# Sums over a head's channels as four 64x64 products in different quadrants of TensorE, beside three moved pieces of order

### What does this kernel compute?

```python
h = rmsnorm(x, norm_g)
aq, ak, av, ao, ai, af, bq, bk, bv, cq, ck, cv, gates = jnp.split(h @ w_in, IN_SPLITS, axis=-1)
...
bq = rmsnorm(heads(bq, B_HEADS), b_qk_g[0])        # 8 heads of 64 channels
bk = rmsnorm(heads(bk, B_HEADS), b_qk_g[1])
...
cq = rmsnorm(cq.reshape(Bn, S, C_HEADS, 2, C_DQK), c_qk_g[0])   # 8 half heads of 64 channels
ck = rmsnorm(ck.reshape(Bn, S, C_HEADS, 2, C_DQK), c_qk_g[1])
...
x = x + token_mixers(...)      # three mixers, gates, output projection
x = x + hier_moe(rmsnorm(x, norm2_g), ...)   # 32 experts, top 2 of a group
```

### What does the change do?

The sum over a head's channels becomes four products of 64 rows by 64 columns with ones, 256 tokens each: rows 0 to 63 to partitions 0 to 63 and rows 64 to 127 to partitions 64 to 127 for the first 256 columns, into `sum_ps`, and crosswise for the second 256, into the bank of the piece that was squared. For this TensorE waits until that bank has been read, and the piece that next uses it waits for `rs_ready`. ScalarE's Ln becomes three instructions (128x256 and twice 64x256, which put the crossed halves back), followed by Exp as before.

Three other pieces of order move. The load of the first constants and then that of norm1_g are issued ahead of ScalarE's table load, and one more product of 256 columns of zeros stands behind TensorE's first transpose. In the piece that is quartered and follows a norm piece that is not (piece 19), the product `s2` stands ahead of the wait for `rs_ready`. In the norm piece that is not quartered and follows a quartered one (piece 17), the head sums stand in the middle of the second half of the products in place of at its start.

```diff
--- before.py
+++ after.py
@@ -875,9 +875,9 @@
 
             @block.scalar
             def _(act):
+                act.dma_start(cst[:, 0:PASSING], consts[:, 0:PASSING]).then_inc(const_in, 16)
+                act.dma_start(small[NORM1:NORM1 + 8, :], norm1_g.rearrange("l (c p) -> (l c) p", p=P)).then_inc(norm1_in, 16)
                 act.preload_act_table_set(LN_EXP_SET)
-                act.dma_start(small[NORM1:NORM1 + 8, :], norm1_g.rearrange("l (c p) -> (l c) p", p=P)).then_inc(norm1_in, 16)
-                act.dma_start(cst[:, 0:PASSING], consts[:, 0:PASSING]).then_inc(const_in, 16)
                 act.dma_start(small[CONVW:CONVW + 32, :], a_conv_w[0].rearrange("w (c p) -> (w c) p", p=P)).then_inc(params_in, 16)
                 act.dma_start(small[CONVB:CONVB + 8, :], a_conv_b.rearrange("l (c p) -> (l c) p", p=P)).then_inc(params_in, 16)
                 for at, g in ((QKG, b_qk_norm_g), (QKG + 2, c_qk_norm_g)):
@@ -991,7 +991,7 @@
                     if i - 1 in quartered and i - 1 in norm_pieces:
                         j = norm_pieces.index(i - 1)
                         if j >= 2:
-                            act.wait_ge(ss_done, j - 1)
+                            act.wait_ge(ss_done, 4 * (j - 1))
                         act.wait_ge(z_ready, quartered.index(i - 1) + 1)
                         act.activation(sq[j % 2], unscaled[j % 2], ACT.Square).then_inc(sq_ready, 1)
                     if i - 1 in quartered and PIECES[i - 1][1] == "ao":
@@ -1009,13 +1009,16 @@
                             act.copy(part_gates, piece_ps[IG % 2][:, 0:SEQ]).then_inc(ig_parts_read, 1)
                     if i >= 1 and i - 1 in norm_pieces:
                         j = norm_pieces.index(i - 1)
-                        act.wait_ge(ss_done, j + 1)
+                        act.wait_ge(ss_done, 4 * (j + 1))
                         if j >= 2:
                             act.wait_ge(qk_ready, j - 1)
                         else:
                             act.wait_ge(conv_ready, len(conv_pieces))
-                        act.activation(rs_w[j % 2], sum_ps[:, :], ACT.Ln, bias=eps, scale=1.0 / B_DH).then_inc(a_step, 1)
-                        steps += 1
+                        act.activation(rs_w[j % 2][:, 0:SEQ], sum_ps[:, 0:SEQ], ACT.Ln, bias=eps, scale=1.0 / B_DH).then_inc(a_step, 1)
+                        for at in (0, 64):
+                            act.activation(rs_w[j % 2][at:at + 64, SEQ:], piece_ps[(i - 1) % 2][64 - at:128 - at, 0:SEQ], ACT.Ln,
+                                           bias=eps[64 - at:128 - at], scale=1.0 / B_DH).then_inc(a_step, 1)
+                        steps += 3
                         act.wait_ge(a_step, steps)
                         act.activation(rs_w[j % 2], rs_w[j % 2], ACT.Exp, scale=-0.5).then_inc(rs_ready, 1)
                     if i in quartered and heads_first:
@@ -1641,6 +1644,7 @@
                 pe.wait_ge(const_in, 16)
                 pe.wait_ge(norm1_in, 16)
                 pe.transpose(sum_ps[:, 0:8], small[0:8, :], c("ident", 8)[:, 0:8]).then_inc(par_ps, 1)
+                pe.matmul(outT_ps[:, 0:SEQ], warm[:, 0:P], warm[:, 0:SEQ], start=True, stop=True)
                 for t in range(TT):
                     for k in range(KD):
                         if k % 4 == 0:
@@ -1751,7 +1755,10 @@
                             pe.wait_ge(par_ready, 2)
                         if shared_bank(i) is sum_ps:
                             pe.wait_ge(shared_read, sum(p < i or p == i and i - 1 in quartered for p in quartered))
-                        pe.matmul(sum_ps[:, :], c("blocks"), sq[j % 2], start=True, stop=True).then_inc(ss_done, 1)
+                        pe.wait_ge(bank_free[(i - 1) % 2], freed(i - 1))
+                        for rows, to, half in ((0, 0, 0), (64, 64, 0), (0, 64, 1), (64, 0, 1)):
+                            pe.matmul((piece_ps[(i - 1) % 2] if half else sum_ps)[to:to + 64, 0:SEQ], ones[rows:rows + 64, 0:64],
+                                      sq[j % 2][rows:rows + 64, SEQ * half:SEQ * half + SEQ], start=True, stop=True).then_inc(ss_done, 1)
 
                 for i in range(NP + DRAIN + 1):
                     if i == 3:
@@ -1767,6 +1774,8 @@
                         ps = piece_ps[i % 2]
                         if i >= 2 and i != IG and i not in quartered:
                             pe.wait_ge(bank_free[i % 2], freed(i - 2))
+                            if i - 2 in norm_pieces:
+                                pe.wait_ge(rs_ready, norm_pieces.index(i - 2) + 1)
                         b = piece_block[i]
                         if b is not None:
                             if i == 0:
@@ -1807,6 +1818,9 @@
                                     pe.wait_ge(bank_free[IG % 2], freed(IG - 2))
                                     input_gates()
                                 product(ps[:, P * (2 - swap):P * (3 - swap)], quarter(i, 1, 1), h_sums[:, 3])
+                                if heads_first:
+                                    pe.wait_ge(w_sums_d, 4 * q + 4)
+                                    product(ps[:, 3 * P:4 * P], s2, h_sums[:, 1])
 
                             if heads_first:
                                 own_products()
@@ -1827,8 +1841,8 @@
                                 pe.wait_ge(w_sums_v, 2 * n + 2)
                             else:
                                 pe.wait_ge(w_sums_d, 4 * q + 4)
-                            product(ps[:, 3 * P:4 * P], s2, h_sums[:, 1])
                             if not heads_first:
+                                product(ps[:, 3 * P:4 * P], s2, h_sums[:, 1])
                                 head_sums(i)
                             ins = product(ps[:, P * (1 + swap):P * (2 + swap)], s4, h[1][1])
                         elif kind == "value":
@@ -1843,10 +1857,13 @@
                                     pe.wait_ge(params_in, 16 * 4)
                                     pe.wait_ge(par_ready, 1)
                                     pe.transpose(sum_ps[:, 0:52], small[0:52, :], c("ident", 52)[:, 0:52]).then_inc(par_ps, 1)
-                                if half:
+                                late = i - 1 in quartered
+                                if half and not late:
                                     head_sums(i)
                                 ch = 2 * (n % 2) + half
                                 for k in range(KD):
+                                    if half and late and k == KD // 2:
+                                        head_sums(i)
                                     if i == 0 and half == 0:
 
                                         pe.wait_ge(hT_ready[k // 4], max(k, 1) % 4 + 1)
```

### What does the profiler show before the change?

How to read it: one execution, slowest core, us unless ns; L and a number is a source line. 1 busy time by engine, 2 the same in 40 slices (tenths; PEclk the granted TensorE clock), 3 DMA queues, 4 the chain that set the end, 5 groups by cost and what they waited for, 6 DMA issues and landing times.

```text
span 560.4 us, 10308 instructions
## 1 busy us (share of the span) xinstructions
PE 544.9 (97%) x4120; PEld 398.1 (71%) x4120; DVE 258.7 (46%) x720; ACT 125.8 (22%) x325; POOL 84.7 (15%) x78
## 2 busy tenths in 40 slices
PE   7999999999989999999999999999999999999995
PEld 4889999997879999999886566555554544444451
DVE  3399988996677566662111235321111211222112
ACT  3101213436453224412000234111111111111101
POOL 0022911200123344440132000000000000000000
PEclk8999999999999999999999999999999999999999
DMA  8985445444034443445959818899999999999982
GB/s 265 317 292 190 165 149 176 151 151 151 13 138 151 151 151 126 143 169 191 415 195 416 373 46 305 326 420 420 419 420 421 421 419 419 419 422 421 420 363 80
DMA packets 41760, 151.38 MB, mean 270 GB/s; under 512 B 6460, under 2 KB 9068, under 8 KB 29292
## 3 DMA queue, kind: packets, MB, share of 16 engines
q1 hardware_dynamic: 40640, 149.51, 68.6%
q10 hardware_dynamic: 1068, 1.15, 0.8%
HBM read 149.60 MB, written 1.06 MB: 269 GB/s over the span
## 4 chain that ended last, share of the span: by engine, by line
PE 87%; DMA 6%; DVE 3%; ACT 2%; issue 1%; SPq 0%; DVEq 0%; ACTq 0%
PE piece L1788 11%; PE sum_ps L600 8%; PE score L600 8%; PE piece L1876 7%; PE piece L1853 7%; PE sum_ps L1788 7%; PE piece L1934 5%; DMA gates<-in_w_e_up_dram 5%; PE score L653 4%; PE piece L671 4%; PE outT_ps L653 4%; PE piece L1786 4%; PE sum_ps L1786 2%; PE value_ps L1788 2%; PE score L1674 2%; PE sum_ps L554 1%
## 5 line engine op out<-in xcount | busy, mean ns | idle before, releaser
L630 DVE COPY work<-score 128x256 f32<-128x256 f32 x8 | 3.4, 425 | 59.7 <-PE score L623 59.7
L630 DVE COPY work<-sum_ps 128x256 f32<-128x256 f32 x8 | 3.4, 425 | 58.0 <-PE sum_ps L623 58.0
L1788 PE MATMUL piece<-mid,expert 128*128 128x128 f32 x240 | 28.9, 275 | 0.0
L1853 PE MATMUL piece<-mid,stream 128*128 128x256 f32 x128 | 28.4, 381 | 0.1
L1788 PEld LDWEIGHTS piece<-mid,expert 128*128 128x128 f32 x240 | 27.9, 192 | 0.5 <-issue 0.5
L1876 PE MATMUL piece<-mid,stream 128*128 128x256 f32 x128 | 28.0, 379 | 0.0
L589 DVE COPY work<-stream 128x256 f32 x56 | 12.6, 289 | 31.4 <-issue 31.4
L1853 PEld LDWEIGHTS piece<-mid,stream 128*128 128x128 f32 x128 | 24.1, 190 | 3.5 <-issue 0.3
L1876 PEld LDWEIGHTS piece<-mid,stream 128*128 128x128 f32 x128 | 24.2, 190 | 3.3
L671 PE MATMUL piece<-work 64*128 64x512 f32 x52 | 25.7, 615 | 0.3 <-ACT work L662 0.3
L1788 PE MATMUL piece<-mid,stream 128*128 128x128 f32 x192 | 23.4, 275 | 0.0
(11 more groups left out here) (416 smaller groups left out, 1307.0 us busy)
## 6 DMA issues: line engine op xcount, KB each, us to landing
stream<-in_w_in_dram SPq DMA_DIRECT2D x10, 2048.0 KB, 8.8
early<-in_w_e_gate_dram SPq DMA_DIRECT2D x11, 1024.0 KB, 19.3
early<-in_w_e_down_dram SPq DMA_DIRECT2D x11, 1024.0 KB, 27.3
expert<-in_w_in_dram SPq DMA_DIRECT2D x5, 2048.0 KB, 8.0
mid<-in_w_e_gate_dram SPq DMA_DIRECT2D x9, 1024.0 KB, 14.6
stream<-in_w_e_down_dram SPq DMA_DIRECT2D x8, 1024.0 KB, 22.9
expert<-in_w_e_up_dram SPq DMA_DIRECT2D x7, 1024.0 KB, 14.0
early<-in_w_e_up_dram SPq DMA_DIRECT2D x7, 1024.0 KB, 26.1
```

The costliest lines, as they stand in the source:

```text
L1788: ins = pe.matmul(out, w_part[:, k, :], h_part[:, k, :], start=(k == 0), stop=(k == 3))
L1853: ins = pe.matmul(ps[:, SEQ * half:SEQ * half + SEQ], w[:, k, P * ch:P * ch + P], hT[:, k, :], start=(k == 0), stop=(k == KD - 1))
```

### What were the times without the change?

| what | value |
|---|---|
| time, median of 3 runs | 560.78 us (560.51 to 562.43) |
| profiled execution | 562.14 us, its span 560.4 us |
| PE (TensorE matmul) busy | 544.9 us, 97% of the span |
| DVE (VectorE), ACT (ScalarE), POOL (GpSimd) busy | 258.7, 125.8, 84.7 us |
| chain that ended last, by engine | PE 87%, DMA 6%, DVE 3%, ACT 2%, issue 1% |
| DMA over the span | 151.38 MB, mean 270 GB/s; about 420 GB/s in most slices of the expert stage |
| granted TensorE clock, mean | 0.994 of full speed |

### What was expected?

The prediction took TensorE to set the pace in the mixers and summed quadrants -1.8, piece 17 -1.0, piece 19 -0.3 and start -0.6 to -3.7 us, so 557.1 us, range 555.0 to 560.6.

### Did it help?

The kernel needs nearly the same time, 0.35% less.

| | median | runs |
|---|---|---|
| before | 561.49 us (560.41 to 565.09) | 20 |
| after | 559.65 us (558.65 to 561.47) | 20 |

The ratio is 0.9965, 95% interval 0.9953 to 0.9977: 2.0 us faster (1.3 to 2.6), where 3.7 were forecast. The profiled execution of the changed kernel took 561.01 us, its span is 559.2 us; PE is busy 546.0 us, ACT 131.4 (125.8 before).

The account below looks back on a forecast made before the run.

Parts of the forecast that it names:

- TensorE sets the pace in the mixers, and that what it saves there reaches the end: Mixers: TensorE is busy 97% of the span, so what its queue loses there should come off the end.
- the head sums in piece 17 may wait for ScalarE later, worth 1.0 us: Piece 17: with the head sums moved, the 0.90 us idle goes, about -1.0 us with its restart.
- the moved product in piece 19 is worth 0.3 us, since the longer Ln eats most of it: Piece 19: a 0.89 us product moves into the 2.25 us wait, Ln ends some 0.5 later: about -0.3 us.
- eight sums in quadrants give 1.8 us: Head sums: four quadrants take about 0.43 + 0.2 = 0.63 us in place of 0.86; eight give about 1.8 us.
- the longer Ln ends inside slack outside piece 19: Outside piece 19: longer Ln and new bank waits should end inside 2.7 us of shared products standing before them.
- the moved start gives 0.6 us: Start: the added product may hold the clock for the transposes, giving up to 1.5 us; counted as -0.6 us.
- The strongest counter-case: Crossed pair waits, sums take 0.86 + 0.2 us, start gains nothing, Ln delays some 3 us: about 564 us; slower 0.07.

### Why the time fell by half of the forecast

The kernel became 2.0 us faster, ratio 0.9965 (0.9953 to 0.9977), and the main cause is two moves of TensorE's order inside the mixers: with these alone the kernel took 559.02 us against 561.64, ratio 0.9951 (0.9934 to 0.9969). The quadrants, after which the change is named, work against it: alone they made the kernel slower, 563.37 us against 561.37, ratio 1.0037 (1.0023 to 1.0051). Half of the forecast, 1.8 of 3.7 us, stood on them; that the time fell at all is owed to the moves.

**That TensorE sets the pace in the mixers, and that what it saves there reaches the end: right.** The two moves shorten the stretch from the first head sum to the scores behind piece 19 from 83.20 to 81.16 us in the trace, and the whole kernel by 2.6 us by the medians (1.7 to 3.7 by the interval of the ratio). A part can be lost on the way: in the trace of these two moves TensorE waited 0.6 us near 296 us for a transfer of the output projection's weights, and 0.9 with the moved start as well, which neither the kernel before nor the whole change did.

**That the head sums in piece 17 may wait for ScalarE later, worth 1.0 us: right.** From the scores ahead of piece 17 to those behind it the kernel before took 11.16 us (130.85 to 142.01), with the moved start, both moves and the old sums 9.99 (129.10 to 139.09): 1.17 less. The idle 0.90 us and its restart are gone.

**That the moved product in piece 19 is worth 0.3 us, since the longer Ln eats most of it: right in mechanism, too high in size.** From the scores ahead of piece 19 to those behind it: 11.85 us before (152.00 to 163.85); 10.96 with the two moves and the old Ln (149.20 to 160.16), so the move itself gives 0.89; 11.72 with the whole change, once the 1.63 us of half clock in its trace are taken off, so 0.13 are left. From the start of Ln to the Exp it took 1.47 us in place of 0.71, which is 0.76 longer and not 0.5.

**That eight sums in quadrants give 1.8 us: wrong, and this is the step that failed.** The concurrency was as argued: the four products start within 0.01 us, and making each set twice added 0.43 us a sum, the time of 256 columns. What was mis-sized is the cost on top. It was taken as 0.2 us from scores and gates; it measured 0.36, of which 0.20 show only in the products behind the sum. So a sum cost 0.79 us in place of 0.86, which is 0.07 us a sum and not 0.23. Six gave that; one, around 102 us, gave 0.21; and the one in piece 19, which the forecast counted too, gave nothing, as it ends before ScalarE is free for its Ln. That is 0.6 us in all. The Trainium skill, TensorEngine Tiling (Array Packing), section Key Properties, says that a change of the tiling mode drains TensorE; the 0.36 us that did not grow with a second set agree with that, though no trace here shows the drain itself.

**That the longer Ln ends inside slack outside piece 19: wrong.** The crossed halves must be put back by ScalarE, and half the partitions do not take half the time: 128x256 took 0.46 us, each 64x256 0.48, so Ln grew from 0.67 us to 1.42. The forecast put 2.7 us of shared products between the sum and the wait for it. From piece 13 on those products are themselves written to `sum_ps`, so the wait stands ahead of them: TensorE idled there 0.34 us. Up to the end of those products the stretch took 11.27 us (88.29 to 99.56) against 10.77 (88.39 to 99.16) with the same orders and the old sums: 0.50 lost, and the 0.07 that its sum gave, so 0.57. Piece 19 lost 0.77 in the same way (11.72 us against 10.95 with the old sums). Together 1.3 us lost against 0.6 gained: by the traces the quadrants cost 0.7 us in the change, where the forecast, less what it took off for Ln in piece 19, had them give 1.2.

**That the moved start gives 0.6 us: not borne out.** With the moved start alone the ratio was 0.9996 (0.9981 to 1.0011), which is 0.2 us, and a gain of 0.6 lies inside the interval. With the one added product of the start alone it was 1.0009 (0.9991 to 1.0026), which excludes more than 0.5 us for it. The granted clock of 0.55 during the transposes, on which the term rested, belonged to the one execution that was profiled: the two other traces with the old start showed 1.00 there, began the transposes at 7.50 and 7.85 us in place of 8.42, and the first piece at 9.96 and 10.29 us in place of 11.95. The clock differed between executions at another place too. Behind piece 19's wait of 2.25 us it stayed at 2.4 GHz (1.00) in the kernel before and fell to 1.2 GHz (0.50) in one that differed only at the start and waited 2.25 us as well. The Trainium skill, TensorE: Matmul & The Clock Gate, Part 1, has it that one kernel shows different numbers of slow matmuls in different runs; these traces agree, with 2.94 us for the 24 records behind that wait in the one and 4.57 in the other.

**The strongest counter-case, that the crossed pair cannot run beside the straight pair: did not happen.** What it feared from the longer Ln did, at less than half the size: 1.3 us of 3.

One thing is left open. Up to the scores behind piece 19 the trace of the quadrants alone loses 0.5 us at full clock, and 2.0 with the half-clock stretch behind that piece's wait (85.19 us against 83.20); by the times they lose 2.1. Their wait in piece 19 is the longest of all (3.09 us, against 2.19 in the whole change), and that it brings the half-clock stretch in most executions would fit. But one trace does not show how often the stretch comes, and that execution, at 561.97 us, was the lowest of twelve with the stretch in it, so what the others lost besides is not known. The mean granted clock over the timed runs (0.9936, against 0.9964 for the kernel before and 0.9966 for the whole change) points the same way but is no price: it also counts the end of the span, where the kernel before shows 0.50 from 558 to 560 us with no product running.

Nor do the times alone show what the quadrants cost inside the whole change: its 2.0 us and the 2.6 us of the two moves have overlapping intervals, and the 0.7 us rests on the traces up to 164 us; behind that, near 296 us, the kernels with the moves and the old sums lose 0.6 and 0.9 us to the wait for weights that the whole change does not have.

### What carries over to other kernels?

A product that is split over quadrants pays for entering and leaving them once for each visit, here 0.36 us, so a single visit of 0.43 us of work per piece earns almost nothing; count also what the next engine must do to put the halves back, and whether its result is waited for ahead of the next block of work or behind it. Moving ready work of 0.89 us into a longer wait of 2.25 us was worth the length of the work, in two kernels to 0.01 us. A difference of 1.6 us between two single traces can be one fall of the granted clock: before it goes into a sum, see whether another execution with the same code at that place shows it.

### What did the runs show of the hardware?

- Four float32 products of 64x64 in four quadrants, 256 columns each, run fully side by side: a second set added 0.43 us. Two that write different partitions of one bank do so at the same time.
- Coming into the quadrants and back to 128x128 cost 0.36 us a visit, part of it in the products behind (1.09 us in place of 0.89).
- ScalarE took 0.48 us for 64x256 and 0.46 for 128x256: half the partitions cost the same.
- Behind the wait in piece 19 the granted clock was 0.50 in two traces in which TensorE had idled 2.19 and 2.25 us, and 1.00 in two in which it had idled 2.24 and 2.25 us. Such a stretch cost 1.63 us there, and 1.45 behind an idle time of 3.09 us.
- The mean granted clock of a run counts idle time too: with the two moves alone it was 0.998, though the clock fell only behind the last product (0.50 from 556 to 558 us).
